# A trunk of six sub-layers on eight cores: the opening's first eight weight tiles reordered, its modulation tiles put later, the condition read as one row

## The chip, the cores and the metric

One Trainium2 chip, 8 cores, one element of the batch on each; the cores run the same program on their own data and do not speak to each other. Times are device microseconds (us) of the slowest core.

## What is computed

`x` is (8, 2048, 1024) float32. Two layers of three sub-layers each: half-SwiGLU, mixer, half-SwiGLU. Cut to what matters here:

```python
def sublayer(x, fn, mod_k, g_pre, g_post, res_weight):
    shift, scale, gate = mod_k[:, 0, None, :], mod_k[:, 1, None, :], mod_k[:, 2, None, :]
    h = rmsnorm(x, g_pre) * (1.0 + scale) + shift
    y = rmsnorm(fn(h), g_post)
    return x + res_weight * gate * y

def swiglu(h, w_in, w_out):
    a, b = jnp.split(h @ w_in, 2, axis=-1)
    return (jax.nn.silu(a) * b) @ w_out

cond = jax.nn.silu(c)                                   # (8, 1024)
for l in range(2):
    mod = (cond @ ada_w[l] + ada_b[l]).reshape(-1, 3, 3, 1024)
    x = sublayer(x, swiglu_1, mod[:, 0], ..., 0.5)
    x = sublayer(x, mixer_l,  mod[:, 1], ..., 1.0)     # layer 1: a state space mixer (S5) whose
    x = sublayer(x, swiglu_2, mod[:, 2], ..., 0.5)     # matrices come from lam, dt, b and c alone
```

The hidden width of the SwiGLU is 2816. The first sub-layer can't begin before `shift` and `scale` of its own modulation are there: 16 of the 24 tiles of 128 values that each sub-layer has.

## The kernel before

**Layout.** Activations lie transposed: 8 channel tiles `k` of 128 partitions by 2048 positions. The sequence is worked in two halves `p` of 1024 positions, each in two blocks `nn` of 512. The blocks of `x` are called x0 to x3 here (x0 and x1 are half 0, x2 and x3 half 1); each is 8 DMAs of 256 KB on SyncE's queue (`load_x`). `x` lives in `xT_sb`, the normed and modulated input `h` of half 0 in `HA`, the SwiGLU's hidden activations in `Ureg`. HB belongs to half 1 later and serves the set-up as scratch before.

**Weight tiles.** `win` goes over 22 weight tiles `m` of 1 MB in HBM, which GpSimd's queue loads and casts to bf16 into a ring of four slots. (The profile counts the 512 KB written.) One step is one weight tile by one block `nn`: 8 matmuls of 128x512 into one PSUM bank, 8 into its neighbour, a Silu on ScalarE from the first bank, a multiply on VectorE from the second into `Ureg` (L397, `Ureg<-ps,Ureg`). The 44 steps of half 0 have 704 matmuls of the form `ps<-HA,ring`; then `wout` starts (`ps<-Ureg,ring`). In the opening a step uses two banks and the next step the other two, so a step's second bank needs the VectorE multiply of two steps earlier.

**Modulation.** A modulation tile is a 512 KB load of `ada_r` and one VectorE instruction that multiplies it with `cond` and sums (`mod_tile`, L500, 128x1024). The first 16 are loaded at the start into `xT_sb` (where half 1 will lie) and `Ureg`. The others are fed one by one from `mod_queue` by `mod_feed(rate)`; they have a single float32 slot of the ring, so each is loaded only when the one before is done. `cond` must lie alike on all 128 partitions; the host hands `c` over already repeated (`cB`, 128x1024).

**The opening, in the order of the program.** Load `cB`, x0, small constants, 16 modulation tiles, x1. Norm statistics of a block: 8 Squares on ScalarE, 8 matmuls with a matrix of ones (`ps<-rstd,consts`, for x1 `ps<-Ureg,consts`), Ln and Exp on ScalarE (`pre_rstd`), then 8 times a VectorE multiply and a ScalarE Identity that writes `HA` (`pre_h`). Eight steps (`win` with `lo == 0`), then `s5_setup`, loads of x2 and x3 (held back until the steps' multiplies `mark[2]` and `mark[4]`, the third and the fifth), `pre_norm(0, 1)` for half 1, the other 18 weight tiles.

**The set-up of the S5 mixer** (`s5_setup`) is mostly VectorE work of class 2 between the multiplies of the steps. Its last part is a loop over 8 blocks `pb`, begun by a memset of HB (16x448), with 12 multiplies, adds and subtracts each: six of 128x512 and six of 128x576. TensorE has 8 transposes (`ps<-consts,HB`) and 16 small float32 matmuls (`ps<-Yreg`, of which 2 stand ahead and 14 follow) in each pb. The 2 need the first half of the pb's six 576 wide instructions, the 14 the second half: the last of all ends with `Yreg<-HB 128x576`. Its results are needed in layer 1 only.

**What sets the order.** No queue order is written by hand: `Prog.schedule` is a list scheduler with a fixed cost for each instruction. It takes of the ready instructions of an engine that of the lowest class (`cls`), then that of the lowest number. A matmul of class below 0 is treated as ready only `slack` ns after its operand (default `SLACK = 700.0`), so that TensorE should not stand waiting for it. What comes out is a fixed order for each engine; on the chip each engine goes through it in order and waits on semaphores.

## Time and profile before

| | |
|---|---|
| median of three runs | 2450.18 us |
| the three runs | 2447.89, 2577.1, 2450.18 us |
| the profiled execution | 2449.08 us |
| its span on the slowest core (core 0) | 2447.5 us |
| spans of the eight cores | 2436.2 to 2447.5 us |
| TensorE busy in the span | 2304.3 us (94%) |
| VectorE, ScalarE, GpSimd busy | 1283.6, 996.4, 316.2 us |

How to read it: the profile is of one execution, and its span is 1.6 us shorter than the time of that execution. TensorE is busy nearly throughout, so what is left to win are the places where it stands. The page's strip of 40 slices (61 us each) shows its only slices under 8 tenths at the very start; what the sections below deal with are the first 263 us, until `wout` of half 0 starts.

### The profile page before, as it was taken

What the parts mean: (1) busy time and instruction counts of PE and PEld (TensorE: products, weight loads), DVE (VectorE), ACT (ScalarE), POOL (GpSimd) and SP (SyncE); (2) the same over time, 40 slices, a digit from 0 to 9 for tenths busy, and PEclk for the clock granted to TensorE, in tenths of its full rate; (3) what the DMA queues carried; (4) which work ended last, traced back from release to release, by engine and by line L of the source; (5) the groups of instructions that cost most, each with busy time, mean ns of one, the idle gap of its engine ahead of it and who ended that gap; (6) DMA issues with size and microseconds to landing.
All of it is one profiled execution on the core that took longest, in us unless ns stands there. A gap on an engine that the chain in (4) does not pass through costs nothing.

```text
span 2447.5 us, 34469 instructions; the slowest of 8 cores (2436.2 to 2447.5 us)
## 1 busy us (share of the span) xinstructions
PE 2304.3 (94%) x11146; PEld 1059.2 (43%) x11363; DVE 1283.6 (52%) x2367; ACT 996.4 (41%) x1529; POOL 316.2 (13%) x456
## 2 busy tenths in 40 slices
PE   2788999999889999999999999998998998999997
PEld 0344444444334444444444444444443443444446
DVE  4488355246788462743281125387265883455215
ACT  2524335143784651631171126353386464342111
POOL 0000121012000003100400120001100000210111
PEclk9899999999999999999999999999899999999999
DMA  9856777745646666676654457745568555469532
GB/s 252 182 132 159 142 148 162 166 107 128 157 111 149 138 141 132 141 153 144 135 119 75 67 84 146 168 102 119 110 133 200 113 112 113 67 135 178 100 58 75
DMA packets 143759, 321.46 MB, mean 131 GB/s; under 512 B 54096, under 2 KB 56528, under 8 KB 143584
## 3 DMA queue, kind: packets, MB, share of 16 engines
q0 software_dynamic: 50400, 161.67, 40.6%
q1 hardware_dynamic: 93184, 157.58, 21.3%
q8 instruction: 95, 1.56, 0.3%
q14 instruction: 80, 0.66, 0.1%
HBM read 445.93 MB, written 36.49 MB: 197 GB/s over the span
## 4 chain that ended last, share of the span: by engine, by line
PE 77%; DVE 10%; issue 4%; DMA 4%; ACT 3%; SPq 2%; DVEq 0%; ACTq 0%; POOL 0%; POOLq 0%
PE ps L381 77%; DVE xT_sb L397 4%; DMA ring<-ada_r 2%; SPq L425 2%; DVE HB L397 2%; DVE Ureg L402 1%; DMA ring<-win_r 1%; DVE Ureg L397 1%; ACT L392 1%; DVE Yreg L402 1%; DVE Yreg L397 1%; ACT HB L392 1%; ACT xT_sb L392 1%; ACT rstd L392 0%; DVE ring L500 0%
## 5 line engine op out<-in xcount | busy, mean ns | idle before, releaser
L381 PE MATMUL ps<-HB,ring 128*128 128x512 bf16 x3505 | 801.5, 381 | 20.9 <-DMA HB<-Yd_scr 7.1
L381 PE MATMUL ps<-HA,ring 128*128 128x512 bf16 x3003 | 685.8, 382 | 48.0 <-DMA ring<-win_r 22.0
L381 PE MATMUL ps<-Ureg,ring 128*128 128x512 bf16 x2413 | 546.9, 382 | 3.1 <-ACT xT_sb L392 0.3
L381 PEld LDWEIGHTS ps<-HB,ring 128*128 128x128 bf16 x3584 | 347.2, 98 | 441.1 <-issue 33.9
L397 DVE TENSOR_TENSOR Ureg<-ps,Ureg 128x512 bf16<-128x512 f32 (+1 forms) x368 | 253.1, 689 | 492.1 <-PE ps L381 437.8
L392 ACT ACTIVATE Ureg<-ps 128x512 bf16<-128x512 f32 (+1 forms) x400 | 237.3, 595 | 582.5 <-PE ps L381 580.3
L381 PEld LDWEIGHTS ps<-HA,ring 128*128 128x128 bf16 x3072 | 298.0, 98 | 406.4 <-issue 59.9
L381 PEld LDWEIGHTS ps<-Ureg,ring 128*128 128x128 bf16 x2464 | 241.4, 98 | 292.1 <-issue 6.7
L392 ACT ACTIVATE Yreg<-ps 128x512 f32<-128x512 f32 (+2 forms) x184 | 105.6, 577 | 466.1 <-PE ps L381 454.1
L425 POOL DMA_DIRECT2D ring<-win_r x176 | 93.6, 532 | 1200.4 <-PE ps L381 1140.3
L397 DVE TENSOR_TENSOR sqt<-ps,Yreg 128x512 bf16<-128x512 f32 (+1 forms) x121 | 79.6, 658 | 309.5 <-ACT Yreg L392 309.4
L500 DVE SCALAR_TENSOR_TENSOR ring<-ring,cond 128x1024 f32<-128x1024 f32 x128 | 155.7, 1217 | 73.8 <-DMA ring<-ada_r 73.8
L392 ACT ACT_TABLE_LOAD x110 | 141.1, 1283 | 76.6 <-PE ps L381 67.1
L392 ACT ACTIVATE rstd<-xT_sb 128x512 bf16<-128x512 f32 (+1 forms) x186 | 113.9, 626 | 77.9 <-DVE xT_sb L397 49.5
L397 DVE TENSOR_TENSOR xT_sb<-xT_sb 128x512 f32<-128x512 f32 (+9 forms) x264 | 124.9, 473 | 26.6 <-ACT xT_sb L392 2.9
L414 POOL TENSOR_TENSOR rstd<-rstd,sqt 128x512 f32<-128x512 f32 (+1 forms) x85 | 108.1, 1271 | 187.3 <-DVE sqt L397 154.5
L402 DVE SCALAR_TENSOR_TENSOR Yreg<-Yreg,consts,rstd 128x512 f32<-128x512 f32 (+1 forms) x152 | 111.4, 733 | 22.3 <-ACT rstd L392 22.3
L425 POOL DMA_DIRECT2D ring<-wout_r x112 | 61.3, 548 | 386.5 <-PE ps L381 380.7
L397 DVE TENSOR_TENSOR Yreg<-xT_sb,rstd 128x512 f32<-128x512 f32 x160 | 100.9, 683 | 12.7 <-ACT rstd L392 12.1
L397 DVE TENSOR_TENSOR xT_sb<-xT_sb,Yreg 128x512 f32<-128x512 f32 (+1 forms) x152 | 101.0, 665 | 12.0 <-DVE Yreg L402 0.8
L392 ACT ACTIVATE xT_sb<-ps 128x256 f32<-128x256 f32 (+2 forms) x128 | 76.3, 601 | 65.1 <-PE ps L381 49.9
L381 PE MATMUL ps<-rstd,consts 128*128 128x512 bf16 x178 | 70.3, 400 | 25.6 <-ACT rstd L392 25.3
(129 smaller groups left out, 1322.2 us busy)
## 6 DMA issues: line engine op xcount, KB each, us to landing
ring<-win_r POOLq DMA_DIRECT2D x176, 512.0 KB, 6.4
ring<-ada_r SPq DMA_DIRECT2D x128, 512.0 KB, 4.4
ring<-wout_r POOLq DMA_DIRECT2D x112, 352.0 KB, 5.0
Xs_scr<-xT_sb SPq DMA_DIRECT2D x24, 512.0 KB, 7.5
xT_sb<-Xs_scr SPq DMA_DIRECT2D x24, 512.0 KB, 5.6
xT_sb<-xT SPq DMA_DIRECT2D x32, 256.0 KB, 10.1
ring<-glu_r POOLq DMA_DIRECT2D x16, 512.0 KB, 5.2
outT<-xT_sb SPq DMA_DIRECT2D x24, 256.0 KB, 7.8
```

The source lines that it names most:

```text
L381: P.op("pe", lambda e: e.matmul(o.ap, l.ap, r.ap, start=start, stop=stop), reads=keys(l, r), writes=keys(o), cost=max(0.8 * l.n, r.n / 2.4 ...
L392: P.op("act", lambda e: e.activation(out=o.ap, in_=i.ap, func=func, bias=raw(bias), scale=raw(scale)), reads=r, writes=w, cost=c, cls=cls, ...
L397: P.op("dve", lambda e: e.tensor_tensor(out=o.ap, in0=a.ap, in1=b.ap, op=op), reads=r, writes=w, cost=(a.n * (1.75 if o.far else 1.0) + 15 ...
L402: P.op("dve", lambda e: e.scalar_tensor_tensor(out=o.ap, in0=a.ap, scalar=raw(s), in1=b.ap, op0=op0, op1=op1), reads=r, writes=w, cost=(a. ...
L414: P.op("pool", lambda e: e.tensor_tensor(out=o.ap, in0=a.ap, in1=b.ap, op=ALU.add), reads=keys(a, b), writes=keys(o), cost=250.0 + 2.2 * a.n)
L425: P.op(q, lambda e: e.dma_start(out=raw(o), in_=raw(i)), reads=list(reads) + keys(i), writes=list(writes) + keys(o), chan=chan, batch=batc ...
L500: P.op("dve", lambda e: e.scalar_tensor_tensor(out=slot_view.ap, in0=slot_view.ap, scalar=1.0, in1=COND.b(0, [[1, 1024]]).ap, op0=ALU.mult ...
```

## The change

Five edits. (1) The condition is read as one row on one partition, Silu is applied to that row, and two matmuls against the row of ones (each 1/1024) spread it over the partitions, with a ScalarE copy that multiplies by 1024. (2) In the first eight steps no modulation tile is fed, and a modulation tile outside the first 16 waits for the multiply of the eighth step (`mark[7:8]`); the rate of the next 18 weight tiles is 0.6 in place of 0.5. (3) Weight tiles 2 and 3 are loaded after the last DMA of x1 has landed, in place of after the 15th and 16th modulation tile. (4) The steps' order is (m, nn) = (0,0), (1,0), (2,0), (0,1), (1,1), (3,0), (2,1), (3,1) in place of all four of block 0 and then all of block 1; the statistics of x1 stand at the third step, not the fourth. (5) The small float32 matmuls of the set-up get `slack=3000.0`.

```diff
         ms(ones, 1.0 / 1024.0)
         b0 = bat()
-        ctmp = Y.f(28672, [[1, 1024]])
-        dma("sp", ctmp, d_c, "cond", b0, 524288)
+        crow = RS.f(0, [[1, 1024]], 0, 1)
+        dma("sp", crow, d_c[0:1, :], "cond", b0, 4096)
...
         load_x(0)
-        act(COND.b(0, [[1, 1024]]), ctmp, AF.Silu)
+        act(SQ.b(0, [[1, 1024]], 0, 1), crow, AF.Silu)
+        for half in range(2):
+            mm(PS(2 + half), CST.b(o_ones, [[1, 128]], 0, 1), SQ.b(half * 1024, [[1, 512]], 0, 1))
+            act(COND.b(half * 1024, [[1, 512]]), PS(2 + half), AF.Copy, scale=1024.0)
...
-                 reads=keys(slot_view, COND.b(0, [[1, 1024]])), writes=keys(slot_view, o), cost=1400.0, cls=0)
+                 reads=keys(slot_view, COND.b(0, [[1, 1024]])), writes=keys(slot_view, o), cost=1400.0, cls=0, after=mark[7:8])
...
         load_x(1)
+        x1_dma = [len(P.ops) - 1]
...
             if s == 0 and p == 0 and lo == 0:
-                slots = [ring_load(d_win[l, f, m], 2048, after=[ada_dma[(9, 12, 14, 15)[m]]]) for m in range(4)]
-                for i in range(8):
-                    nn, m = i // 4, i % 4
+                slots = [ring_load(d_win[l, f, m], 2048, after=[ada_dma[(9, 12)[m]] if m < 2 else x1_dma[0]]) for m in range(4)]
+                for i, (m, nn) in enumerate(((0, 0), (1, 0), (2, 0), (0, 1), (1, 1), (3, 0), (2, 1), (3, 1))):
                     pa = (i % 2) * 2
-                    if i == 3:
+                    if i == 2:
                         pre_stats(0, 0, 1, slot=lambda k: U.b(36864 + k * 1024, [[1, 512]]), after=[last[0], mark[1] - 1])
...
                     mark.append(len(P.ops) - 1)
-                    if nn:
-                        mod_feed(feed)
...
-                        mm(o, lr, Y.f(so["cpr"] + pp * 576, [[1, 128]], p0, 64), start=True, stop=False, cls=-1)
-                        mm(o, li, Y.f(so["cpi"] + pp * 576, [[1, 128]], p0, 64), start=False, stop=True, cls=-1)
+                        mm(o, lr, Y.f(so["cpr"] + pp * 576, [[1, 128]], p0, 64), start=True, stop=False, cls=-1, slack=3000.0)
+                        mm(o, li, Y.f(so["cpi"] + pp * 576, [[1, 128]], p0, 64), start=False, stop=True, cls=-1, slack=3000.0)
...
-        win(0, 0, 0.5, 4, NM)
+        win(0, 0, 0.6, 4, NM)
```

What the scheduler makes of it. TensorE at the start, before and then with the change (`HA,ring` are matmuls of the steps, 16 to a step; `Ureg,consts` the statistics of x1):

```order
L381 MATMUL ps<-rstd,consts 128x512 x8
L381 MATMUL ps<-HA,ring 128x512 x50
L381 MATMUL ps<-Ureg,consts 128x512
L381 MATMUL ps<-HA,ring 128x512 x2
L381 MATMUL ps<-Ureg,consts 128x512
```

```order
L381 MATMUL ps<-sqt,consts 128x512 x2
L381 MATMUL ps<-rstd,consts 128x512 x8
L381 MATMUL ps<-HA,ring 128x512 x34
L381 MATMUL ps<-Ureg,consts 128x512
L381 MATMUL ps<-HA,ring 128x512 x2
L381 MATMUL ps<-Ureg,consts 128x512
```

The statistics of x1 are spread over the fourth step before (matmuls 50 to 64) and over the third now (34 to 48), the one that needs weight tile 2.

VectorE from the last multiply of the first 16 modulation tiles on, as a piece of the difference (L500 and L503 are the modulation tile in the two kernels, `Ureg<-ps,Ureg` the steps' multiply, `Yreg<-xT_sb,rstd` the norm of x1):

```order
-L500 SCALAR_TENSOR_TENSOR ring,consts<-ring,cond 128x1024
 L397 TENSOR_TENSOR Ureg<-ps,Ureg 128x512 x3
-L500 SCALAR_TENSOR_TENSOR ring,consts<-ring,cond 128x1024
-L397 TENSOR_TENSOR Ureg<-ps,Ureg 128x512
 L397 TENSOR_TENSOR Yreg<-xT_sb,rstd 128x512 x8
-L500 SCALAR_TENSOR_TENSOR ring,consts<-ring,cond 128x1024
 L397 TENSOR_TENSOR Ureg<-ps,Ureg 128x512 x2
```

Three modulation tiles stood ahead of and among the first six multiplies; the first now stands behind the eighth. Counted over the whole order, the memset that begins the pb loop stands behind 16 multiplies and 5 modulation tiles before, behind 19 and 3 with the change; the last `Yreg<-HB 128x576` of the loop behind 37 and 15 before, behind 40 and 15 with the change.

ScalarE around the Squares of x3 (`rstd<-xT_sb`, which need x3 landed; `Ureg<-ps` is the Silu of a step), before and then with the change:

```order
L392 ACTIVATE rstd<-rstd 128x512
L392 ACTIVATE Ureg<-ps 128x512
L392 ACTIVATE Yreg<-Yreg 128x32 x2
L392 ACTIVATE Ureg<-ps 128x512 x3
L392 ACTIVATE rstd<-xT_sb 128x512 x2
L392 ACTIVATE Ureg<-ps 128x512 x8
```

```order
L392 ACTIVATE rstd<-rstd 128x512
L392 ACTIVATE Ureg<-ps 128x512 x2
L392 ACTIVATE Yreg<-Yreg 128x32 x2
L392 ACTIVATE Ureg<-ps 128x512
L392 ACTIVATE rstd<-xT_sb 128x512 x2
L392 ACTIVATE Ureg<-ps 128x512 x11
```

The first two of these Squares stand behind the Silu of the 12th step before and behind that of the 11th now.

On TensorE the last 14 of the small float32 matmuls stand behind 603 of the 704 matmuls of half 0 before, with 4 statistics matmuls behind them, and behind 662 with none behind them now; the first transpose of the loop stands behind 304 and 333. From the start of `wout` on, the orders of TensorE, ScalarE and GpSimd are the same in both kernels; of VectorE and SyncE a few modulation tiles change places with their neighbours.

## Rows read from the trace of the kernel before

**Rows 1.** Busy time by stretch (start:end, length, engines, clock, DMA share, GB/s).

```profile
60.52:80.50 19.98, 9.29 (x32) 3.49 (x33) 6.70 (x11) 8.84 (x15) 0.00 (x0) 0.77 0.53 135
99.90:142.50 42.60, 37.97 (x171) 16.45 (x172) 29.72 (x116) 11.28 (x20) 3.00 (x6) 1.00 0.76 165
142.50:238.30 95.80, 84.58 (x585) 43.77 (x595) 90.06 (x151) 37.34 (x60) 4.74 (x9) 1.00 0.62 152
238.30:262.70 24.40, 24.24 (x132) 11.78 (x135) 14.60 (x25) 19.30 (x30) 1.58 (x3) 1.00 0.53 123
```

**Rows 2.** Waits of TensorE from 0 to 100 us: total, times, longest.

```profile
PE ps L381 <- DMA ring<-win_r: 22.0, 1, 22.0
PE ps L381 <- ACT HA L392: 10.4, 2, 5.8
PE ps L381 <- DVE Ureg L397: 5.9, 1, 5.9
```

**Rows 3.** Waits of TensorE from 100 to 263 us.

```profile
PE ps L381 <- DVE Yreg L397: 10.2, 11, 2.1
PE ps L381 <- DVE Ureg L397: 2.4, 2, 1.9
PE ps L381 <- ACT Ureg L392: 1.5, 1, 1.5
```

**Rows 4.** TensorE in order of time: start, length, instructions, idle before and releaser.

```profile
42.53 1.86 PE L381 MATMUL ps<-HA,ring 128*128 128x512 bf16 x4 [21.97 <-DMA ring<-win_r]
50.23 10.29 PE L381 MATMUL ps<-HA,ring 128*128 128x512 bf16 x36 [5.83 <-ACT HA L392]
66.43 0.59 PE L381 MATMUL ps<-HA,ring 128*128 128x512 bf16 x1 [5.91 <-DVE Ureg L397]
75.36 0.59 PE L381 MATMUL ps<-Ureg,consts 128*128 128x512 bf16 x2
80.50 9.23 PE L381 MATMUL ps<-HA,ring 128*128 128x512 bf16 x31 [4.54 <-ACT HA L392]
262.69 71.60 PE L381 MATMUL ps<-Ureg,ring 128*128 128x512 bf16 x325
```

**Rows 5.** VectorE in order of time.

```profile
64.45 1.23 DVE L500 SCALAR_TENSOR_TENSOR ring<-ring,cond 128x1024 f32<-128x1024 f32 x1 [14.14 <-DMA ring<-ada_r]
114.06 1.29 DVE L397 TENSOR_TENSOR HB<-Yreg,HB 128x512 f32<-128x512 f32 x2
123.21 1.23 DVE L500 SCALAR_TENSOR_TENSOR ring<-ring,cond 128x1024 f32<-128x1024 f32 x1 [2.37 <-DMA ring<-ada_r]
138.29 0.43 DVE L422 MEMSET HB<- 16x448 bf16 x1
236.54 0.68 DVE L397 TENSOR_TENSOR Ureg<-ps,Ureg 128x512 bf16<-128x512 f32 x1
237.14 0.74 DVE L397 TENSOR_TENSOR Yreg<-HB 128x576 f32<-128x576 f32 x1
```

**Rows 6.** ScalarE at the Squares of x3.

```profile
119.80 1.15 ACT L392 ACTIVATE rstd<-xT_sb 128x512 bf16<-128x512 f32 x2 [7.62 <-DMA xT_sb<-xT]
```

**Rows 7.** DMAs issued at 1.06, 37.02, 44.37, 96.39 us: size, time to landing; last: all loads of win_r, shortest, median, longest.

```profile
Yreg<-cB SPq DMA_DIRECT2D x1, 512.0 KB, 4.3
...
xT_sb<-xT SPq DMA_DIRECT2D x1, 256.0 KB, 26.2
...
ring<-win_r POOLq DMA_DIRECT2D x1, 512.0 KB, 11.5
...
xT_sb<-xT SPq DMA_DIRECT2D x1, 256.0 KB, 23.3
...
DMA to landing us min/median/max: 4.8/6.4/20.9
```

**Rows 8.** Busy time by stretch, columns as in rows 1.

```profile
8.00:20.00 12.00, 3.86 (x8) 0.79 (x8) 1.87 (x4) 4.60 (x8) 0.00 (x0) 1.00 0.97 269
20.00:36.00 16.00, 0.56 (x2) 0.05 (x1) 14.84 (x27) 5.44 (x7) 0.69 (x1) 1.00 1.00 342
```

## The prediction

> **What bounds the kernel now.** I read the stretches first. From 262.7 us on, when `wout` starts, TensorE is busy without a break for long; before that it stands. In the set-up (99.9 to 238.3) it idles 4.6 and 11.2 us while VectorE is busy 90.06 of 95.8 us [rows 1]: there VectorE is the bound, and what the scheduler gives TensorE to do changes only where TensorE stands. The waits say for whom: 22.0 us for the first weight tile, 10.4 for the modulated input, 5.9 for a step's multiply [rows 2]; in the set-up 10.2 us for set-up operands on VectorE, 2.4 and 1.5 for steps' multiplies and Silus [rows 3]. In order of time: TensorE begins in earnest at 50.23, gets through 40 matmuls (two and a half steps) by 60.52, stands 5.91, does the rest of four steps and the statistics of x1 until 75.95, stands 4.54, and resumes at 80.50 [rows 4]. The 5.91 are a modulation tile that stands ahead of the multiplies in VectorE's order and waited 14.14 us for its data [rows 5]. Two more loads make engines stand in order: x3, for which ScalarE stood 7.62 us [rows 6], and a modulation tile that came 2.37 us late [rows 5]. I write H for the resumption at 80.50, T8 for the end of the eighth step (99.9, where the second stretch of [rows 1] begins) and W for the start of `wout` (262.7). Before W the engines' orders differ, behind it hardly, so the gain is taken at W.
>
> **The change, part by part.**
>
> *Condition.* 512 KB leave the loads ahead of everything. At the 269 GB/s of 8 to 20 us [rows 8] they are 1.9 us; at 342 they are 1.5; the whole load took 4.3 [rows 7]. I take 1.9, since the loads that follow run at that rate. The new path (a row of 4 KB, a Silu, two matmuls, two copies) I cost at nothing: its results are needed by the first modulation tile, and that lands only after the 2 MB of x0, 7.8 us at the same rate. If that cover went, its five instructions, none over 1.3 us like the other ScalarE work here [rows 6], would cost about 4. So the sixteenth modulation tile is 1.9 us earlier, and TensorE resumes at 48.3 in place of 50.23.
>
> *x1 ahead of weight tiles 2 and 3.* The last of x1 was issued at 37.02 and landed 26.2 us later, at 63.2, with both weight tiles (2 MB of reads) in between [rows 7]. The sixteenth tile landed about 2.8 us ahead of 50.23 (its multiply of 1.23, two small ones, an Identity), at 47.4, and lands at 45.5 now. The 2.1 MB of x1 behind it take 6.1 us at 342 GB/s and 7.8 at 269 [rows 8]; I take 7.0, since no cast load runs beside them: x1 is there at 52.5. Bounds: 51.6, and 61.3 if only the condition's 1.9 us come off.
>
> *Weight tile 2* is issued then, not at 44.37. Its load took 11.5 us under full load; over all 176 loads the median is 6.4, the shortest 4.8 [rows 7]. With tile 3 and small loads right behind it I take 7.5: it lands at 60.0. Bounds 4.8 to 11.5, and 20.9 is the longest of all. The Trainium skill, DMA: Bandwidth & Descriptors, section on the anatomy of one DMA, fits 2.0 us plus the bytes over 436 GB/s for a load of GpSimd's queue. That would be 4.4 us for the 1 MB read, an estimate by that page; the median of this trace does not bear it out [rows 7], and the sum would come out about 3 us lower by it.
>
> *Steps one to three.* The modulation tiles between the multiplies are gone, and with them the 5.91. In their place: after two steps (32 matmuls) TensorE is at 60.52 less 8 matmuls of 0.216 (71.6 us over the 331 that stand in that row's place [rows 4]) less 1.9, that is 56.9, and stands until tile 2 is there at 60.0: 3.1 us. Both the third step and x1's statistics are queued behind that wait. The stretch with the two old waits had a granted clock of 0.77 [rows 1], that is a fall from 2.4 to 1.2 GHz after both standstills in it. The new one is shorter than either (3.1 against 5.91 and 4.54), so it may keep the clock or not; I let it cost ten matmuls at half speed: 10 x 0.43 + 14 x 0.216 = 7.3 us for the 16 matmuls of the step and 8 of the statistics (5.2 if the clock holds). End 67.3. Then, as before, 4.55 us for Ln, Exp, the norm and the first Identity (75.95 to 80.50): **H = 71.9**, 8.6 earlier. But three steps are done, not four.
>
> *Steps four to eight.* The two steps that wait for the modulated input take 9.23 us together [rows 4]; then 48 matmuls and 8 of the next statistics, 12.1 us, and 0.8 for a Silu behind a table load: **T8 = 94.1**, 5.8 earlier. Weight tile 3 has until 81 to land, so its delay is hidden.
>
> *x3.* Its loads wait for the fifth step's multiply. Before, its last DMA was issued at 96.39 and landed at 119.7 [rows 7], 39.2 after H. The fifth step's multiply is now the second of a pair (0.6 later), and a modulation load that ran beside it (0.5 MB, 1.9 us) is gone: 71.9 + 39.2 + 0.6 - 1.9 = 109.8. ScalarE's order has the Squares behind the 11th Silu, and those of steps 12 onward behind the Squares, so ScalarE stands again from about 104; two Squares (1.15) and a Silu (0.6) later the 12th multiply can start, at 111.8. TensorE loses under 1 us by it, since two steps are in flight.
>
> *VectorE up to the loop.* The same set-up work follows the 12th multiply now that ran from 114.06 to the memset at 138.29 [rows 5]: 24.2 us, less the 2.37 of waiting and that modulation tile (1.15 to the next start), less 5 multiplies of 0.6, plus 7 multiplies and 2 modulation tiles: 24.2 again. The memset starts at 111.8 + 0.6 + 24.2 = 136.6, 1.7 earlier.
>
> *The loop.* 138.29 to 237.88 [rows 5] is 99.6 us for 96 set-up instructions, 21 multiplies of steps, 10 modulation tiles. The new order has 21 multiplies and 12 tiles in it, so plus 2.3: the last set-up instruction ends at 238.5, 0.6 us later than before. The gain is that TensorE has by then 662 matmuls behind it, not 603. It can have: from T8 these are 534 x 0.216 = 115.3, plus some 19 for the set-up's own matmuls (84.58 busy less 299 x 0.216 and 4 statistics, [rows 1]) and 1.7 of statistics, which is 230, so it stands some 8 us in this section, 15.8 before. The slack of 3000 moves TensorE's places once and doesn't quicken VectorE; alone I put it at under 2 us, and cost it inside this sum.
>
> *The tail to W.* From 237.88 to 262.69 were 24.8 us with 101 matmuls of steps and 4 of statistics behind the last fourteen; 59 and 4 fewer are 13.6 less. **W = 238.5 + 24.8 - 13.6 = 249.7**, 13.0 earlier.
>
> *Afterwards* the orders of TensorE, ScalarE and GpSimd are the same, and no wait there hangs on the absolute time. The profiled execution took 2449.08; less 13.0 is 2436.1. The median of the three runs is 1.1 above it, so I say 2437.
>
> **Rivals.**
>
> *VectorE is not the bound* (0.15). If x3 is there by 107, the restart of the set-up is no longer held by it and VectorE comes up to 2.5 us sooner; if it makes up more in the loop, TensorE alone sets W: 94.1 + 576 x 0.216 + 21 for all set-up matmuls + 1.7 = 241.2, a gain of 21.5. Time 2429 to 2434. For it: VectorE idles 12.9 of the 42.6 us ahead of the loop [rows 1]. Against it: with 2 more modulation tiles than before the loop has no idle time to give, 90.06 of 95.8 us being busy [rows 1].
>
> *x3 comes no sooner* (0.15). Its last DMA took 23.3 us to land where the median weight load takes 6.4 [rows 7]: the DMA engines are full then, and if the bytes of all loads up to there set its landing, not its own issue, x3 stays at 119.7. Then all that follows moves by 9.9: gain 3.1, time 2447. Against it: of 20 us between 60.52 and 80.50 the DMA engines are busy 0.53 [rows 1], so there is room for work to move up into.
>
> *The weight tile is late: slower* (0.10). The mechanism is one place: TensorE's order has step three and the statistics behind tile 2, and tile 2 is now issued behind x1. If x1 isn't relieved (61.3) and the load takes 16 us, between its own 11.5 and the longest, 20.9 [rows 7], it lands at 77.3, 17.3 later than forecast; H, x3 and W follow: W = 267.0, time 2454. It decides from a landing at 73.0 on. Against it: the two cast loads are out of x1's way. The same section of that page of the Trainium skill puts most of a DMA's fixed cost in its completion; by that rule each link x1, tile 2 pays it once more in series, about 2 us by the page, and this is inside the 7.5.
>
> **How the numbers follow.** The forecast has 0.60, its own range from the bounds of x1, of the load and of the clock, 2432 to 2442. The three rivals have 0.15, 0.15 and 0.10. The range reaches up to the case of x3 and down over half of the first rival: 2431 to 2448; left out are 0.10 above and about 0.08 below. Two per cent, about what a measurement of this kernel can tell from no change, are 49 us: more than all standstills of TensorE between its start and W together, and more than any rival costs. So within 2% has 0.98, and 0.01 stands on each side for what I have not seen.
>
> **What would show it.** Right: tile 2 lands near 60, TensorE stands about 3 us before it and none for a modulation tile; H near 72, T8 near 94; the Squares of x3 start near 110 behind a wait of ScalarE; memset near 137, last `Yreg<-HB 128x576` ending near 238.5; waits on set-up operands still there, some 8 us; W near 250. Wrong: a memset ahead of 130 or waits on `Yreg` near nothing (first rival); x3 near 120 (second); tile 2 behind 73 (third); a difference of spans that isn't the difference at W.

## The result and the profile after

| | before | changed |
|---|---|---|
| median, 20 runs each | 2455.8 us | 2445.61 us |
| profiled execution, and its slowest core's span | 2449.08, 2447.5 (core 0) | 2441.95, 2440.4 (core 2) |
| mean span of its eight cores | 2441.0 | 2433.9 |
| W, mean of the cores / latest core | 260.3 / 263.1 | 249.9 / 254.7 |
| span behind W, mean of the cores | 2180.7 | 2184.0 |
| TensorE's waits 100 to 263 / W to 340 / 340 to 550, means | 12.8 / 0.1 / 0.6 | 6.3 / 2.3 / 1.6 |

The ratio is 0.9964 (0.9947 to 0.9982): 8.8 us less, between 4.4 and 13.0. Forecast were 13.0. The medians are over all 20 runs, but the ratio leaves out those in which all cores of a die were held at a lower clock and took some per cent longer; the others are called counted runs. I name cores here, since what decides is how they differ. The chip's cores come in pairs 0-1, 2-3, 4-5, 6-7.

TensorE of the changed kernel in order of time, core 0 and then its neighbour core 1 (start, length, instructions, idle before and releaser); they answer to [rows 4]:

```profile
48.78 8.86 PE L381 MATMUL ps<-HA,ring 128*128 128x512 bf16 x28 [5.61 <-ACT HA L392]
63.52 1.01 PE L381 MATMUL ps<-HA,ring 128*128 128x512 bf16 x2 [5.87 <-DMA ring<-win_r]
75.17 9.76 PE L381 MATMUL ps<-HA,ring 128*128 128x512 bf16 x32 [4.61 <-ACT HA L392]
```

```profile
49.13 8.43 PE L381 MATMUL ps<-HA,ring 128*128 128x512 bf16 x28 [5.26 <-ACT HA L392]
60.04 1.01 PE L381 MATMUL ps<-HA,ring 128*128 128x512 bf16 x2 [2.48 <-DMA ring<-win_r]
71.47 4.85 PE L381 MATMUL ps<-HA,ring 128*128 128x512 bf16 x11 [4.61 <-ACT HA L392]
```

The wait for the multiply (5.91) is gone, and a wait for weight tile 2 stands in its place. On core 1 tile 2 is there at 60.04 and H is 71.47, as forecast (60.0, 71.9). On core 0 it is there at 63.52, and H is 75.17. GpSimd issued the load at 54.66 on core 1 and at 55.80 on core 0:

```profile
54.66 1.05 POOL L425 DMA_DIRECT2D ring<-win_r  x2 [7.38 <-DMA xT_sb<-xT]
```

```profile
55.80 1.05 POOL L425 DMA_DIRECT2D ring<-win_r  x2 [8.88 <-DMA xT_sb<-xT]
```

So from issue to TensorE's first matmul on the tile were 5.4 us on the one and 7.7 on the other. The other pairs do the same: 5.2 on cores 3, 5, 7 and 7.2 to 7.5 on 2, 4, 6. The core of a pair that has its tile later is called the late core here, the other the early one. The longer standstill also costs clock. Busy time by stretch (start:end, length, engines, granted clock, DMA share, GB/s), core 0, which had waited 5.87, and then core 3, which had waited 0.61:

```profile
58.00:64.00 6.00, 0.48 (x2) 0.24 (x3) 0.51 (x1) 3.02 (x6) 0.00 (x0) 0.68 0.95 147
```

```profile
58.00:64.00 6.00, 5.39 (x25) 2.28 (x24) 0.88 (x2) 4.74 (x9) 0.00 (x0) 1.00 0.43 84
```

Core 0's waits from 0 to 100 us (total, times, longest; [rows 2]) and its stretches from 94.1 to W ([rows 1]):

```profile
PE ps L381 <- DMA ring<-win_r: 27.2, 2, 21.4
PE ps L381 <- ACT HA L392: 10.2, 2, 5.6
```

```profile
94.10:142.50 48.40, 48.40 (x227) 21.97 (x226) 35.16 (x123) 17.46 (x28) 4.22 (x8) 1.00 0.74 163
142.50:241.30 98.80, 91.66 (x618) 44.85 (x616) 92.20 (x155) 38.73 (x64) 5.28 (x10) 1.00 0.66 159
241.30:254.70 13.40, 13.40 (x83) 6.66 (x82) 10.41 (x18) 12.49 (x19) 0.53 (x1) 1.00 0.55 148
```

TensorE has no idle time ahead of the loop now, and 7.1 us in it where 11.2 were.

From the first matmul on tile 2 to H are 9.95 us on cores 3, 5 and 7, which kept full clock there, and 11.4 to 12.7 on the others.

The set-up, core 0: the Squares of x3, then the memset, the last set-up instruction and TensorE's waits from 100 to 263, as [rows 5, 6] and [rows 3]:

```profile
110.54 1.15 ACT L392 ACTIVATE rstd<-xT_sb 128x512 bf16<-128x512 f32 x2 [2.90 <-DMA xT_sb<-xT]
```

```profile
138.13 0.43 DVE L422 MEMSET HB<- 16x448 bf16 x1
240.56 0.75 DVE L397 TENSOR_TENSOR Yreg<-HB 128x576 f32<-128x576 f32 x1
```

```profile
PE ps L385 <- DVE HB L397: 5.9, 5, 1.9
PE ps L381 <- ACT rstd L392: 1.0, 1, 1.0
```

TensorE's waits changed in kind: those for `Yreg`, 10.2 us on this core before, are gone on all cores, and it waits ahead of the transposes, for `HB`, instead (4.2 to 6.0 us; 0.7 before).

On core 1 x3's Squares start at 103.72 with no wait, and the memset at 134.30. Behind W, core 2; TensorE, then SyncE's queue and VectorE:

```profile
290.34 4.91 PE L381 MATMUL ps<-Ureg,ring 128*128 128x512 bf16 x22 [0.35 <-DVE sqt L397]
297.74 28.87 PE L381 MATMUL ps<-Ureg,ring 128*128 128x512 bf16 x130 [2.49 <-DMA ring<-wout_r]
```

```profile
258.74 24.58 SPq L425 DMA_DIRECT2D Td_scr<-Kd_scr  x8
```

```profile
288.25 1.22 DVE L503 SCALAR_TENSOR_TENSOR ring<-ring,cond 128x1024 f32<-128x1024 f32 x1 [15.71 <-DMA ring<-ada_r]
```

The same two on this core before:

```profile
255.98 16.60 SPq L425 DMA_DIRECT2D Td_scr<-Kd_scr  x8
```

```profile
287.24 1.23 DVE L500 SCALAR_TENSOR_TENSOR ring<-ring,cond 128x1024 f32<-128x1024 f32 x1 [8.29 <-DMA ring<-ada_r]
```

This is read from the bottom: eight copies of the set-up's result hold SyncE's queue for 24.58 us (16.60 before). The modulation tiles stand behind them. VectorE waits 15.71 us for one (8.29 before), a product (`sqt`) that GpSimd's next add needs is behind that in its order (the add waits 13.38 us, until 290.30), and GpSimd's load of a `wout` tile behind the add. TensorE stands for that tile. Before, it stood nowhere between W and 340 on this core.

### The profile page after: what moved, and what is told of

Its sections match the earlier page's. It is cut to its first block, busy times and chain, and to the rows that moved or that the text cites. A ratio compares the mean times of both kernels' runs of the same rounds, so it can differ in the third digit from the quotient of the medians.

```text
span 2440.4 us, 34487 instructions; the slowest of 8 cores (2423.6 to 2440.4 us)
## 1 busy us (share of the span) xinstructions
PE 2303.0 (94%) x11147; PEld 1058.4 (43%) x11365; DVE 1286.1 (53%) x2367; ACT 1000.5 (41%) x1533; POOL 317.5 (13%) x456
## 4 chain that ended last, share of the span: by engine, by line
PE 74%; DVE 12%; issue 5%; DMA 3%; SPq 3%; ACT 3%; DVEq 0%; ACTq 0%; POOLq 0%; POOL 0%
PE ps L381 74%; DVE xT_sb L397 6%; SPq L425 3%; DVE HB L397 2%; DMA ring<-win_r 1%; DVE Ureg L397 1%; DVE Ureg L402 1%; DMA xT_sb<-xT 1%; DVE Yreg L402 1%; ACT HB L392 1%; DVE Yreg L397 1%; ACT L392 1%; DVE ring L503 1%; ACT rstd L392 1%; DVEq L244 0%
## 5 line engine op out<-in xcount | busy, mean ns | idle before, releaser
L503 DVE SCALAR_TENSOR_TENSOR ring<-ring,cond 128x1024 f32<-128x1024 f32 x128 | 156.5, 1223 | 51.4 <-DMA ring<-ada_r 51.2
L392 ACT ACT_TABLE_LOAD x112 | 143.7, 1283 | 75.3 <-PE ps L381 67.2
L392 ACT ACTIVATE rstd<-xT_sb 128x512 bf16<-128x512 f32 (+1 forms) x186 | 114.1, 626 | 69.2 <-DVE xT_sb L397 50.5
L397 DVE TENSOR_TENSOR Yreg<-xT_sb,rstd 128x512 f32<-128x512 f32 x160 | 100.7, 685 | 11.4 <-ACT rstd L392 10.9
```

Source lines behind the costliest of these rows:

```text
L392: P.op("act", lambda e: e.activation(out=o.ap, in_=i.ap, func=func, bias=raw(bias), scale=raw(scale)), reads=r, writes=w, cost=c, cls=cls, ...
L397: P.op("dve", lambda e: e.tensor_tensor(out=o.ap, in0=a.ap, in1=b.ap, op=op), reads=r, writes=w, cost=(a.n * (1.75 if o.far else 1.0) + 15 ...
L503: P.op("dve", lambda e: e.scalar_tensor_tensor(out=slot_view.ap, in0=slot_view.ap, scalar=1.0, in1=COND.b(0, [[1, 1024]]).ap, op0=ALU.mult ...
```

## The experiments

Names that begin with a_ are the changed kernel with an edit, those with b_ the kernel before with one. All are timed against the kernel before on the same chip. W, waits and the time behind W are means over the eight cores of the profiled execution; "apart" is the mean distance of the spans within a pair, over the counted runs (5.9 to 6.8 for the kernel before). Kernels with one letter were timed together on one chip: compare ratios within a letter first.

| kernel | ratio (95%) | W mean / latest | waits W to 340 | behind W | apart |
|---|---|---|---|---|---|
| changed | 0.9964 (0.9947-0.9982) | 249.9 / 254.7 | 2.3 | 2184.0 | 9.7 |
| a_td_late (A) | 0.9971 (0.9949-0.9992) | 251.2 / 255.1 | 0 | 2181.8 | 11.1 |
| a_gate (A) | 1.0046 (1.0024-1.0068) | 255.3 / 258.0 | 0 | 2206.1 | 6.2 |
| a_costs (A) | 0.9958 (0.9943-0.9972) | 235.7 / 238.8 | 7.7 | 2198.2 | 11.1 |
| b_slack (A) | 1.0015 (0.9996-1.0035) | see text | 2.3 | 2183.4 | 6.9 |
| b_nomod (B) | 0.9996 (0.9987-1.0006) | 258.1 / 260.2 | 0 | 2181.3 | 7.1 |
| b_order (B) | 0.9988 (0.9979-0.9998) | 256.7 / 259.3 | 0 | 2180.6 | 7.1 |
| b_cond (B) | 0.9995 (0.9986-1.0005) | see text | 0 | 2179.9 | 6.5 |
| a_earlywin (B) | 0.9988 (0.9979-0.9998) | 252.1 / 257.2 | 1.9 | 2183.4 | 10.2 |
| a_feed03 (C) | 0.9993 (0.9976-1.0010) | 249.8 / 253.1 | 1.6 | 2185.1 | 12.0 |
| a_mid (C) | 0.9966 (0.9954-0.9979) | 249.1 / 252.2 | 1.9 | 2184.4 | 10.7 |
| a_mid_td (C) | 0.9948 (0.9926-0.9970) | 248.8 / 251.7 | 0 | 2181.9 | 7.8 |
| a_oldorder (C) | 1.0010 (0.9988-1.0032) | 258.2 / 260.9 | 1.3 | 2184.7 | 9.1 |
| a_t3late (D) | 0.9996 (0.9978-1.0014) | 251.7 / 258.0 | 2.2 | 2184.0 | 11.8 |
| a_mid_x3 (D) | 0.9969 (0.9952-0.9987) | 253.2 / 258.9 | 0 | 2181.5 | 9.0 |
| a_mid_costs_td (D) | 0.9983 (0.9949-1.0016) | see text | 6.8 | 2198.2 | 7.8 |
| a_noslack (D) | 0.9954 (0.9937-0.9971) | 251.0 / 254.6 | 0 | 2181.0 | 7.8 |
| a_mid_ns (E) | 0.9953 (0.9939-0.9966) | 251.2 / 255.6 | 0 | 2183.6 | 7.7 |
| a_mid_ns_td (E) | 0.9983 (0.9974-0.9993) | 250.7 / 255.2 | 0 | 2189.7 | 8.6 |

### Each edit alone

**b_cond**: the condition's row alone.

```diff
-        dma("sp", ctmp, d_c, "cond", b0, 524288)
+        dma("sp", crow, d_c[0:1, :], "cond", b0, 4096)
```

> The kernel before with the condition read as one row and spread by two matmuls, nothing else. As forecast: TensorE resumes 1.9 us sooner after its first standstill (48.3 in place of 50.2), H 1 to 2 sooner, W 1.0 to 1.9 sooner (261), ratio 0.9992 to 0.9996. Rival (the five new instructions are not covered): TensorE resumes at 50 to 52, ratio 1.000 to 1.001.

TensorE resumes at 48.9 in the mean, 50.5 before; x3 not sooner (117.4, 117.6). Six cores have W at 259.3 in the mean, 1.0 earlier. The condition's new path is covered. Cores 6 and 7 have W at 270: last section.

**b_nomod**: the guard of the modulation tiles alone.

```diff
-  ... writes=keys(slot_view, o), cost=1400.0, cls=0)
+  ... writes=keys(slot_view, o), cost=1400.0, cls=0, after=mark[7:8])
-                    if nn:
-                        mod_feed(feed)
```

> The kernel before with one of the four edits alone: no modulation tile among the first eight steps (their multiplies wait for the eighth step's mark), feed 0.6. Theory M (the standstill of 5.9 us that the modulation tile causes in step three is most of the gain): TensorE gets through four steps without it, but x1's statistics wait for x1, which still lands near 63, so H (TensorE resumes) is 76 to 78 in place of 80.5 and not 74.6; x3's loads follow by as much; W 256 to 259 in place of 262.7; ratio 0.998 to 0.9995. Rival (edits only work together): H stays at 79 to 80 since x1 sets it, and since two more modulation tiles lie in the set-up W stays at 261 to 264, ratio 0.9995 to 1.001.

H moves by more than the theory asked (73.5 from 79.5), W by 2.2 only: x3's Squares start at 113.4 (117.6), but the memset at 141.1, later than the 135.9 of before. It follows the Squares by 27.7 us on every core, where it followed by 18.3 in the mean: less of the set-up is done ahead of them. Both theories had part; the ratio is the rival's.

**b_order**: the interleaved order and the loads behind x1, alone.

```diff
-  after=[ada_dma[(9, 12, 14, 15)[m]]]
+  after=[ada_dma[(9, 12)[m]] if m < 2 else x1_dma[0]]
-  for i in range(8):
-      nn, m = i // 4, i % 4
+  for i, (m, nn) in enumerate(((0, 0), (1, 0), (2, 0), (0, 1), (1, 1), (3, 0), (2, 1), (3, 1))):
```

> The kernel before with the interleaved order and weight tiles 2 and 3 loaded behind x1, nothing else. Modulation tiles stay among the steps. Theory M: with tiles still between the multiplies VectorE holds the pairs of TensorE's banks, the wait moves to another step, H 77 to 80, W 259 to 262, ratio 0.998 to 1.000. Theory S (loading tile 2 behind x1 is what parts the two cores of a pair): the landing of tile 2 differs by 3 to 5 us between the even and the odd core of each pair here too, and so does W. Rival to S (the split comes from the shorter opening as a whole): W differs by under 2.5 us within each pair.

It is the edit worth most alone: W 3.6 earlier, 0.9988. Tile 2's landing is 3.2 to 4.0 apart in every pair, the even core late in three pairs, the odd in 2-3. W is 3.9 to 5.6 apart, where before 2.2 to 5.1 were. So the split comes with this edit, but theory S, that the load chained behind x1 makes it, is only half of it (a_earlywin).

**b_slack**: the slack alone.

```diff
-  ... start=True, stop=False, cls=-1)
+  ... start=True, stop=False, cls=-1, slack=3000.0)
```

> The kernel before with the slack of 3000 for the small float32 matmuls of the set-up and nothing else. Theory A (the slack shifts TensorE's place once and does not quicken VectorE): TensorE's waits on set-up operands fall from 10 us by 2 to 3, wout starts 1 to 3 us earlier, time within 3 us of before. Rival B (the slack removes the waits): they fall to about nothing, wout starts 8 to 10 us earlier on every core, time 8 to 10 us less, and this edit alone is the gain of the whole change.

No gain, and 2.3 us of waits behind W that before does not have. Six cores had W at 262.6, 2.3 later than before; TensorE's waits of 100 to 263 fell to 9.7 to 11.4 on them. (Cores 0 and 1 had W at 275: last section.) And the waits change in kind as in the changed kernel: on core 2 none is for `Yreg` and 6.7 us are for `HB`, 8.4 and 0.7 before.

The four edits alone make 1.0 + 2.2 + 3.6 and nothing, 6.8 us of W; together they make 10.4.

**a_oldorder**: the changed kernel with the old order and loads of the first eight steps (b_order's diff, undone).

> The changed kernel with the old order of the first eight steps and the old loads of the weight tiles: it keeps the condition's row, no modulation tile among the eight steps, and the slack. If the parts add up from their single runs (mean W 1.0 earlier for the condition, 2.2 for the modulation tiles): mean W 257, ratio 0.998 to 0.9995. If the parts only work together, by the modulation tiles no longer ahead of the multiplies: H 72 to 74 and W 252 to 254, ratio 0.996 to 0.9975.

H is 72.2 as "only together" says, but W 258.2 as the parts would add up, and the ratio shows no gain. What is lost is x3: issued at 83.06 on core 0, its Squares start at 110.10 behind a wait of 9.88, the memset at 138.04, 6.0 behind the changed kernel's in the mean of the cores (140.2 and 134.2). In the old order the four tiles come free in close order and GpSimd sends their successors at 81.02, 81.88, 86.97 and 91.28, beside x3; in the changed kernel's core 0 at 84.67, 85.53, 95.04 and 98.92. I read the later x3 from that; it wasn't tried by itself.

### The two cores of a pair

**a_feed03**: `win(0, 0, 0.3, 4, NM)`, hardly another order.

> The changed kernel with a feed rate of 0.3 in place of 0.6 for the steps after the first eight; the resulting order differs in 12 places on TensorE and VectorE, so it is nearly a second run of the changed kernel, on this chip. If one core of each pair is late by chance of the loads, and not by its place: the split at H and at W is there again (4 to 6 us in at least three pairs), and in some pairs it is the other core that is late; slowest W 254 to 256, mean W 250 to 252, ratio 0.995 to 0.998. Rival: the split hangs on the core's place, always the even core late; or the mean W moves by over 2 us, then the feed rate matters.

The split is there in all pairs (tile 2 2.8 to 3.4 apart, W 4.7 to 6.4), and the odd core is late in three of them: the late core is not given by its place. Mean W is 249.8: the profile of the changed kernel repeats to 0.1 us. The ratio does not, on another chip: 0.9993.

**a_earlywin**: tiles 2 and 3 loaded as before, ahead of x1.

> The changed kernel, but weight tiles 2 and 3 are loaded when they were before, ahead of x1. Theory S: with no load chained behind x1, tile 2 is there in time on all cores (TensorE does not wait for it), x1 lands at 59 to 62, H is 68 to 71 on all cores with a spread within a pair under 2.5 us, W 246 to 250 on all cores, and the slowest core is 3 to 5 us faster than in the changed kernel: 2438 to 2442, ratio 0.9935 to 0.995. Rival S2 (x1 early is needed, and the split comes from the memory that a pair shares): one core of each pair stays 4 to 6 us behind at H and at W, ratio as the changed kernel's, 0.996 to 0.998.

Theory S falls. No core waits for tile 2, H is level within 1.8 us in each pair, and yet x3's Squares are 3.4 to 5.3 apart and W 2.7 to 5.3. And H is 73.3, not 68 to 71: x1 is late, and TensorE waits 2.5 to 4.8 us for its Squares, until 62 to 63.

**a_t3late**: tile 3 issued when tile 2 has landed.

```diff
+  slots.append(ring_load(d_win[l, f, 3], 2048, after=[len(P.ops) - 1]))
```

> The changed kernel, but weight tile 3 is issued when tile 2 has landed, not right behind it. Theory P (the two cores of a pair share what the loads pass through; the early core's tile 3 runs beside the late core's tile 2): the late core's load of tile 2 takes 5.5 to 6.5 us in place of 7.1 to 7.7, it lands by 61.5 where 62.0 to 63.5 were, the early core's still takes 5.1; the difference within a pair at tile 2's landing falls from 3.5 to 4.3 to under 2.5 us, slowest W 252 to 253.5, ratio 0.001 below the changed kernel's. Rival (a core's own tile 3 slows its own tile 2): both cores' loads of tile 2 shorten alike by 0.5 to 2 us. Second rival (neither): landings as in the changed kernel, split of 3.5 to 4.3.

Theory P is borne out in part. The loads took 5.2 and 6.4 us on cores 0 and 1, 6.3 and 5.2 on 2 and 3, 6.2 and 6.3 on 4 and 5, 5.3 and 5.4 on 6 and 7 (7.2 to 7.7 on the late cores of the changed kernel, 5.2 to 5.4 on the early ones); tile 2 is 0.3 to 1.9 apart in place of 3.4 to 4.3. That a core's own tile 3 slows its tile 2 does not fit the early cores, whose loads became no shorter; but the edit holds tile 3 back on both cores of a pair, so that the late core gains by its neighbour's alone isn't shown. But W is 5.1, 0.9, 4.6 and 5.3 apart and the time no better: x3, 8 loads beside all others, parts them again (102.3 and 108.3 on cores 0 and 1).

**a_mid**: tile 2 ahead of x1, tile 3 behind it, the best of both orders.

```diff
-  after=[ada_dma[(9, 12)[m]] if m < 2 else x1_dma[0]]
+  after=[ada_dma[(9, 12, 14)[m]] if m < 3 else x1_dma[0]]
```

> The changed kernel, but weight tile 2 is loaded ahead of x1 (behind the fourteenth opening modulation tile) and only tile 3 behind x1. Theory C (each load behind x1 costs where TensorE waits for it; x1 and tile 2 both needed early, 1 MB less ahead of x1 than before): tile 2 is there by 57, x1 by 57 to 59, TensorE does not wait for tile 2, its clock stays up, H 69 to 71 on the early cores and 71 to 73 on the late ones, slowest W 251 to 253, ratio 1 to 1.5 us per 1000 below the changed kernel's of this call. Rival (what a pair shares sets H: the bytes ahead of x1 and tile 2 are the same whatever their order): H 72 to 75 on the slowest, W and ratio as the changed kernel's.

H is 67.6 to 69.0 on all eight cores, 3.6 earlier than in the changed kernel and never apart by more than 0.9. But mean W gains 0.8. x3's Squares start at 105.5 on average (104.4) and now hold the memset, which follows them by 26.3 to 26.5 us on six cores: it is at 132.1, only 2.1 earlier. And the loop behind it takes 103.6 us, 1.3 longer, 1.0 of it more waiting of VectorE for modulation tiles. On its cores 1 and 2 (W 252.2 and 248.1), ScalarE at x3 and VectorE at core 1's memset:

```profile
108.49 1.15 ACT L392 ACTIVATE rstd<-xT_sb 128x512 bf16<-128x512 f32 x2 [7.35 <-DMA xT_sb<-xT]
```

```profile
103.22 1.15 ACT L392 ACTIVATE rstd<-xT_sb 128x512 bf16<-128x512 f32 x2 [3.22 <-DMA xT_sb<-xT]
```

```profile
134.76 0.43 DVE L422 MEMSET HB<- 16x448 bf16 x1
```

Its ratio lies 0.0027 below a_feed03's on the same chip, about 6.6 us; the intervals touch.

**a_mid_x3**: x2 and x3 loaded behind the second and third step, on a_mid_td.

```diff
-        load_x(2, [mark[2]])
-        load_x(3, [mark[4]])
+        load_x(2, [mark[1]])
+        load_x(3, [mark[2]])
```

> a_mid_td with the loads of x2 and x3 issued two and three steps sooner (behind the second and the third step in place of the third and the fifth). Theory X (with H level at 68 to 70, x3's landing is what parts the cores; memset follows x3's Squares by 26.3 us until VectorE's own floor near 130): x3 lands at 82 to 92, no wait of ScalarE for it, memset at 129 to 131 on all eight cores, split of W within a pair under 2 us, slowest W 248 to 250 in place of 251.7, ratio 0.001 to 0.0015 below a_mid_td's 0.9948: 0.993 to 0.994. Rival: x2 and x3 now run beside tile 3 and the set-up's own loads; TensorE waits for tile 3 at step six, or VectorE for set-up operands, H or memset 3 to 6 later, ratio 0.995 to 0.998.

The rival. ScalarE waits for x3 no longer than 2.4 us, but VectorE now waits for the set-up's own operand, which stands behind x3 on SyncE's queue: 7.9 to 11.9 us on the late core of each pair, at most 7.0 on the other. Core 6:

```profile
DVE Yreg L397 <- DMA HB<-bim_r: 11.9, 1, 11.9
```

Memset 129.6 to 139.3, latest W 258.9. The loads put ahead make another one late.

### VectorE or TensorE

**a_gate**: no queued modulation tile before the set-up's last instruction.

```diff
-  cost=1400.0, cls=0, after=mark[7:8])
+  cost=1400.0, cls=0, after=mark[7:8] + gate)
+                if pb == 7:
+                    gate.append(len(P.ops) - 1)
```

> The change, with no modulation tile of the queue multiplied on VectorE before the set-up's last instruction (15 of them stand ahead of it in the change). Theory A (the loop's pace is set by the order that the scheduler laid out, with TensorE given about 31 matmuls of the steps per block beside it, and VectorE is only just behind): the last set-up instruction comes some 17 us earlier, but TensorE has only 562 matmuls behind it by then, and wout starts at most 3 us earlier than with the change, TensorE still standing 5 to 8 us in the set-up. Rival B (VectorE's total work is the limit, as the prediction's sum has it): 12 tiles less in the loop are 13.8 us, wout starts 8 to 10 us earlier, up to where TensorE alone sets it (241), TensorE's waits near nothing, time 2435 to 2437.

VectorE is through its set-up at 216.7, 19.8 us sooner, and W is 5.4 later. The set-up's matmuls on f32 fill more time in it, though each takes as long: fewer run at the same time. By form (count, busy us and mean ns, idle before), a_gate's core 4 and then the changed kernel's core 4:

```profile
L381 PE MATMUL ps<-Yreg 64*32 64x128 f32 x256 | 26.5, 272 | 0.2 <-DVE Yreg L397 0.2
```

```profile
L381 PE MATMUL ps<-Yreg 64*32 64x128 f32 x256 | 17.6, 273 | 0.0
```

So 8.9 us of W are there; that the other order is the reason wasn't tried. And 22.0 us of waits come at 340 to 550 us. On core 4 21.04 of them are for ScalarE, which stands 21.72 for a spill of x; its last copies are issued at 517.97, behind postponed modulation loads on SyncE's queue. What VectorE is spared early comes back there.

**a_costs**: the planner's costs set to this trace's durations.

```diff
-  cost=max(0.8 * l.n, r.n / 2.4 + 2.2) * (4 if r.f32 else 1)
+  cost=max(0.8 * l.n, r.n / 2.4 + 2.2) * (2.24 if r.f32 else 1)
-  cost=120.0, cls=cls, slack=2500.0)
+  cost=66.0, cls=cls, slack=2500.0)
```

(and 60 ns more for a set-up instruction of VectorE)

> The change, with three costs of the scheduler set to what the trace shows: small float32 matmul 124 ns in place of 222, transpose 66 in place of 120, set-up work on VectorE 60 ns more each for the gap behind a dependent instruction. Theory A (TensorE stands in the set-up because these costs make it faster, and VectorE slower, than planned, which no slack mends): its waits between 100 us and the start of wout fall from 6 or 7 us to under 3, wout starts 3 to 5 us earlier on every core; the set-up's end moves behind the start of wout, so its burst of copies comes later still and the wait for a tile of wout stays or grows, time 0 to 4 us under the change. Rival B (VectorE has no time to give, so whatever is planned TensorE waits for it): waits stay at 6 us and wout starts where it does now.

TensorE's waits ahead of W fall from 6.3 to 0.2 and come back as 7.7 from W to 340, part of the set-up being done there. The ratio can't be told from the changed kernel's.

**a_td_late**: the eight copies one by one, after the first eight steps of half 1.

```diff
+            if m < 8:
+                tcopy(m, [len(P.ops) - 1])
```

> The change, with the 8 copies of the set-up's Toeplitz table (Td<-Kd, 512 KB each) issued one by one after the first eight weight tiles of half 1, not in one burst when the set-up ends. Theory A (the gain of the opening is partly given back right behind it: a modulation tile queued on SyncE behind the burst holds VectorE for about 15 us, the statistics and with them GpSimd's adds and weight loads stand behind it, and TensorE waits 2.6 us for a tile of wout): that wait goes on all cores, VectorE's long wait for a modulation tile near 270 to 290 us goes, start of wout unchanged, time 2 to 3 us under the change. Rival B (the loads of the weights themselves are late there because both cores of a pair share the memory, whatever the burst): wait stays at 2 to 3 us, time unchanged.

The wait is gone on all cores and the time behind W is 2.2 us less: the burst at the head of the chain above is the cause. The ratio shows nothing of it.

**a_noslack**: the changed kernel without the slack (b_slack's diff, undone).

> The changed kernel without the slack of 3000 on the set-up's matmuls. By the prediction's term the slack is worth under 2 us: TensorE has 23 matmuls fewer behind it at the last set-up instruction (639 against 662), 5.0 us of work; if VectorE's pace is the bound, C16 stays at 234 to 236 mean less one modulation tile or so, and the mean W is 1 to 4 us later, 251 to 254, ratio 0.0005 to 0.0015 above the changed kernel's. Rival: VectorE finishes the set-up as much sooner and W stays within 1 us of 249.9, ratio as the changed kernel's.

W is 1.1 later, as expected; but the waits behind W are 0 and the time there 3.0 less. All seven kernels with the slack, the copies in one burst and their set-up ending just ahead of W have 1.3 to 2.3 us of that wait (in a_gate it ends long before, in a_costs behind W); all six without the slack have at most 0.1. The ratio, 0.0010 below the changed kernel's, is inside both intervals; it is apart from a_t3late's 0.9996 on its own chip and a_feed03's 0.9993 on another, both with the slack. The slack moves set-up work of TensorE behind steps, the last result comes later against W (its store was 5.7 us ahead of W before, 2.4 behind it in the changed kernel, at W without the slack; core 2), and the burst moves with it into the stretch in which `wout` loads. Over the counted runs the cores of a pair are 7.8 apart, where the changed kernel has 9.7 and a_feed03 12.0.

**a_mid_td**, **a_mid_ns**, **a_mid_ns_td**: the pairs and the three of tile 2 ahead of x1, late copies and no slack.

> The same as a_mid, and the eight copies of the set-up's result are issued one by one after the first eight steps of half 1 in place of one burst ahead of a modulation tile. Theory A (the burst's wait costs 2 to 3 us behind W on every core): TensorE's waits between W and 340 us are 0, the mean time behind W is 2 to 3 us less than in a_mid, ratio 0.001 below a_mid's. Rival: the copies beside the steps of half 1 make weight tiles late there, waits between 340 and 550 us grow by what was saved, ratio as a_mid's.

> The changed kernel with weight tile 2 loaded ahead of x1 and without the slack. If both act as seen alone: H 68 to 69 on all cores, no wait of TensorE between W and 340, mean W 249.5 to 250.5, mean time behind W 2181, mean span over the runs 2430 to 2432 with 7 to 9 us between the cores of a pair, ratio 0.993 to 0.995. Rival (the slack's waits are set by how early W comes, not by the slack): waits of 1 to 3 us come back between W and 340, ratio 0.9955 to 0.9965.

> The same with the eight copies issued one by one after the first eight steps of half 1. If the slack was what made the burst cost anything, the late copies bring nothing more: ratio within 0.001 of a_mid_ns's, 0.993 to 0.995. Rival (the copies late also relieve the loads at 340 to 550, as the smaller distance within pairs of a_mid_td, 7.8 against 10.7 us, says): 0.001 to 0.0015 below a_mid_ns's.

a_mid_td does what theory A says: no wait from W to 340, 2.5 us less behind W than a_mid. With 2437.48 us and 0.9948 it has the lowest median and ratio of the study, but its interval overlaps those of the changed kernel, a_mid, a_noslack and a_mid_ns. a_mid_ns does not add to a_noslack (0.9953 and 0.9954), its H is 69.6, 1.2 later than a_mid's, and its time behind W is 2183.6 with no wait to 340. And without the slack the late copies do harm: TensorE waits 4.4 to 6.6 us for a step's multiply on all cores at 340 to 550 (core 4), and the ratio is 0.0030 above a_mid_ns's, the intervals apart:

```profile
PE ps L381 <- DVE Ureg L397: 5.4, 1, 5.4
```

Neither theory had that, and why the multiply is late wasn't tried. The findings don't add up freely.

**a_mid_costs_td**: a_mid_td with a_costs' costs.

> a_mid_td with the planner's costs set to this trace's durations (f32 matmul of the set-up 2.24 in place of 4 times a bf16 one, transpose 66 ns, set-up VectorE instruction 60 ns longer). If TensorE's 8 us of waits ahead of W are lost time: they fall to 0 to 2, and with the copies issued late only 2 to 4 us of them come back behind W: mean span 2425 to 2428, ratio 0.9925 to 0.994. Rival (VectorE's work is the sum, and TensorE's waits only move behind W): waits of 5 to 8 us between W and 340, mean span 2430 to 2432, ratio as a_mid_td's, 0.9945 to 0.9955.

The rival: 6.8 us of waits between W and 340. On six cores W is at 230.2 to 232.0, on cores 4 and 5 at 258, see below; five of its nine counted runs lie at 2436.92 to 2439.4 us, four at 2458.98 to 2463.61. Exactly these four have a pair of cores at a mean granted clock of 0.975 or less, so its ratio of 0.9983 mixes two cases.

## Why the prediction was right and wrong

The changed kernel gained less than forecast. For the mean core of the profiles the difference can be told in full: of 13.0 us, 2.6 were never there to win, since the sum began at a late core, 3.3 were given back behind W, where the prediction put nothing, and 7.1 are left.

**Right.** The mechanism and its places, for the mean core: TensorE resumes behind its first tile at 49.0 (48.3 forecast), tile 2 at 60.9 (60.0), H 72.0 (71.9), W 249.9 (249.7). TensorE waits for no modulation tile ahead of H. 6.3 us of waits in the set-up (8), and the last set-up instruction ends at 236.5 (238.5). That these agree to 0.2 us at H and W is luck in part, as the next paragraphs show. And the waits on `Yreg`, which were to stay, are gone; by the prediction's own list that was a sign of its first rival, but the slack does it (b_slack has it too), while waits of like size stand at the transposes.

**Wrong in size: the landing of x1, and one core's rows taken for eight.** The sum took its start from core 0 of before, nearly the latest of eight (W 262.7, mean 260.3), and came out at what the mean core does now. Core 0 itself has W at 254.7, 8.0 earlier; the mean core gained 10.4, and between the latest of before and after (263.1 and 254.7) are 8.4. The term that was mis-sized ahead of H is x1: forecast there at 52.5, it landed at 52.9 to 55.3. It came 8.0 us behind the sixteenth modulation tile in the mean, not 7.0, and that tile at 46.0, not 45.5. Tile 2 was issued at 54.5 in the mean, 2.0 late. On the late cores that is the whole error: issue at 55.2, then 7.5 us to the first matmul (7.5 forecast) and 12.0 to H (11.9), so H came at 73.7 to 75.3. On the early cores errors cancel: issue at 53.4 to 54.7, but only 5.2 to 5.4 us to the first matmul. The mean H of 72.0 is made of these two groups.

**Wrong: "Afterwards ... no wait there hangs on the absolute time."** 3.3 of the 10.4 us are given back behind W: 2.2 in the chain of the copies, 1.0 more at 340 to 550, where only the later core of each pair waits (2.8 to 3.9 us) for a `win` tile, while SyncE's queue spills x. The orders there are the same, as said; but SyncE's burst hangs on when the set-up's last store is done, not on W. On core 2 that store is issued 1.7 us later and W comes 6.5 earlier, so it went from 5.7 us ahead of W to 2.4 behind. 10.4 less 3.3 is the 7.1 by which the mean span fell.

**Wrong: the slack "cost inside this sum" at a gain under 2.** By a_noslack's profile it gains 1.1 at W and costs 3.0 behind it. The prediction asked what it does to TensorE's places, not to the store that ends the set-up.

**x3** came sooner than forecast: Squares at 104.4 (109.8), and the memset 2.4 sooner. That was the first rival's condition, "If x3 is there by 107", met on six cores. VectorE made up 2.0 of its 2.5 us. The rival's rest fell: a_gate takes VectorE out of the way, TensorE waits 2.6 us from 100 to 263, and W is 255.3, not 241.2. 8.9 us of that are the f32 matmuls that overlap less there (core 4). In the changed kernel W less TensorE's waits is 243.6, so the price of TensorE's own work was 2.4 too low.

**Wrong in size: the tail.** From the last set-up instruction to W are 13.2 to 13.4 us on every core, not 11.2; that and the 2.0 by which VectorE ended sooner cancel. The prediction counted 59 step matmuls and 4 of statistics less behind the last fourteen float32 matmuls, but measured from VectorE's last instruction. Between the two stood 0.46 us before. Now they are 2.68 apart on core 0, with other matmuls in between. The last fourteen (28 records), core 0 before and then changed:

```profile
238.34 1.74 PE L381 MATMUL ps<-Yreg 64*32 64x128 f32 x28
```

```profile
243.99 1.74 PE L381 MATMUL ps<-Yreg 64*32 64x128 f32 x28
```

Core 0's last stretch above has 83 matmuls where [rows 1] have 132, 49 fewer and not 63. Without the slack (a_noslack) 66 step matmuls on core 0 fill a longer tail, 17.1 us, and the set-up's last instruction ends at 234.0 in the mean: the slack sets how much is left for the tail, which the prediction had as costed inside the sum.

**The other rivals** did not come: x3 at 120 no, tile 2 behind 73 no; the latest was 63.5.

**Still open.** How much of the 8.8 us is this: profiles say 7.1 for the mean core, and the same program nearly (a_feed03) measured 0.9993 on another chip. A part may be the clock of the last section. A pair with a mean granted clock under 0.980 was in 23 of 116 counted runs of before beside the experiments, and in none of 14 of the changed kernel; before's runs beside the changed kernel have no record of it. On the chip of A and D, where 16 of 49 had it, leaving such runs out raises the ratios of medians of the a_ kernels with no such run of their own by 0.0005 to 0.0013, some 1 to 3 us.

## What to carry to other kernels

Work a change out on the core that ends last and on its neighbour: a load chained behind another landed at two times on the two cores of each pair here, and the maximum over eight takes the later one. When a stretch gets shorter, look which events behind it hang on another clock than the engine that you follow, here a burst of copies on a queue, and move them with it or past it. Test each part of a change with the rest in place and alone: here one of four, the slack, gave nothing alone; in company its profile is 1.9 us longer in the mean span than the one without it (2433.9 and 2432.0), which the ratios can't tell apart.

## What the runs showed of the hardware

**The two cores of a pair get the same load at different speed.** Two cores that issue the same 1 MB load 1.1 us apart have it after 5.4 and 7.7 us; with the next load held back on both, and issued 0.25 apart, after 5.2 and 6.4. The Trainium skill, Trainium Architecture — The Big Picture, section "What's actually on the chip", has two cores share one stack of memory; the pairs in these traces agree with it. Equal programs end apart within a pair: 5.9 to 6.8 us in the mean for the kernel before, 9.7 for the changed one. No run here shows that the memory alone does it.

**A third clock in one pair.** b_cond, stretch 180 to 238 us, core 2 and then core 6:

```profile
180.00:238.00 58.00, 52.19 (x373) 26.86 (x372) 53.59 (x89) 24.24 (x40) 2.64 (x5) 1.00 0.61 152
```

```profile
180.00:238.00 58.00, 57.13 (x354) 28.58 (x358) 52.20 (x87) 20.66 (x33) 2.64 (x5) 0.82 0.67 141
```

From 80 to 238 us cores 6 and 7 were granted 0.78 to 0.82 and kept close to 0.81 from 100 us on, between the two levels, and W came 11 us later than on the other six; then they had 1.00 for the same dense work. Cores 0 and 1 of b_slack (W 12 us later) and 4 and 5 of a_mid_costs_td (27 us) had it too, each time both cores of one pair. The last one's two groups of times, some 21 us apart, fit it. What sets it off is open. The Trainium skill, TensorE: Matmul & The Clock Gate, section "Seeing it yourself", names a limit of 13/16 for a whole die with three cores in dense matmuls; 0.81 agrees, the whole die does not (core 4 beside them had 1.00 from 137 on), nor does its holding while the load lasts.
